# An encoder trunk on one core: combine, norm and Fourier mixer as one stage in token order, with the channel transform folded into the weight

### What is the reference?

```python
x = x + hier_moe(...)                       # layer 0: y_assign = yb[dest] * gate, two per token, added to x
h = rmsnorm(x, norm_mix[1])
x = x + fourier_mixer(h, w_fourier[0])
h = rmsnorm(x, norm_ffn[1])

def fourier_mixer(h, w_f):                  # 4 groups of 256 channels, 1024 tokens
    b, s, d = h.shape
    hg = h.astype(jnp.float32).reshape(b, s, FOURIER_GROUPS, FOURIER_GROUP_DIM)
    f = jnp.fft.fft2(hg, axes=(1, 3), norm='ortho').real
    return f.reshape(b, s, d).astype(h.dtype) @ w_f
```

### What was edited?

It does three things.

1. `combine`, `norm_transpose` and `fourier` of layer 1 become one stage, `combine_fourier`. It works on pairs of mirrored tiles as their expert rows arrive: VectorE combines, norms, takes sum and difference of the pair and folds the mirrored channels of each group, which leaves 128 channels per group and no transposes; TensorE accumulates the cosine and sine transforms of the tokens over the four pairs.
2. The channel transform is applied to the weight instead of to the data. `route` of layer 0 computes the transformed weight in 8 units of 128 x 1024 (4 float32 matmuls and 2 subtracting matmuls each), splits each unit into a high and a low fp32r part on ScalarE, and stores both in HBM (8 MB in all). `norm_transpose` of layer 0 asks for the raw weight (4 MB) behind the expert weights.
3. The last product runs as three fp32r passes (high x high, high x low, low x high) per group of channels instead of a float32 matmul.

The diff, cut:

```diff
--- before.py
+++ after.py
@@ norm_transpose, SyncE, after the expert weights are asked for @@
+                if fourier_weights is not None:
+                    fourier_weights.load(sp)
@@ route @@
+                if fw is not None:
+                    for u in range(2 * GROUPS_F):
+                        sp.wait_ge(fhr, u + 1)
+                        sp.dma_start(g.fourier_rows[u % 2, 0, :, u // 2, :], fh[:, u % 2, :].bitcast(F32)).then_inc(fst[u % 2], 16)
+                        sp.wait_ge(flr, u + 1)
+                        sp.dma_start(g.fourier_rows[u % 2, 1, :, u // 2, :], fl[:, u % 2, :].bitcast(F32)).then_inc(fst[u % 2], 16)
+                    for n in range(2):
+                        sp.wait_ge(fst[n], 32 * GROUPS_F)
...
+                def fourier_unit(u):
+                    wait(pe, flr, u - 1)
+                    gr = u // 2
+                    for half in range(2):
+                        n = slice(half * HALF, (half + 1) * HALF)
+                        for k in range(2):
+                            last = nc.tensor.matmul(unit_ps(u)[:, half, :], fw.ch[:, u % 2, k, :], fw.w[:, k, gr, n], start=k == 0, stop=k == 1)
+                    last.then_inc(fm, 1)
+                def fourier_rest(u):
+                    pe.wait_ge(fhr, u + 1)
+                    for half in range(2):
+                        last = nc.tensor.matmul(unit_ps(u)[:, half, :], fw.nident[:], fh[:, u % 2, half * HALF:(half + 1) * HALF], start=False, stop=True,
+                                                skip_group_check=True)
+                    last.then_inc(fsub, 1)
+                if fw is not None:
+                    pe.wait_ge(fw.ready, 4)
+                    fourier_unit(0)
+                    fourier_unit(1)
+                    fourier_rest(0)
+                    fourier_unit(2)
+                    fourier_rest(1)
                 pe.wait_ge(ch, 1)
-                ranks = g.ps[:, 1, 0:T * EXPERTS]
+                ranks = g.ps[:, 0, 0:T * EXPERTS]
...
+                if fw is not None:
+                    for u in (3, 4):
+                        fourier_unit(u)
+                        fourier_rest(u - 1)
...
+                if fw is not None:
+                    for u in range(5, 2 * GROUPS_F):
+                        fourier_unit(u)
+                        fourier_rest(u - 1)
+                    fourier_rest(2 * GROUPS_F - 1)
...
+                def fourier_hi(u):
+                    act.wait_ge(fm, u + 1)
+                    wait(act, fst[u % 2], 32 * (u // 2))
+                    nc.scalar.activation(fh[:, u % 2, :], unit_ps(u).rearrange("p a n -> p (a n)"), ACT.Copy).then_inc(fhr, 1)
+                def fourier_lo(u):
+                    act.wait_ge(fsub, u + 1)
+                    nc.scalar.activation(fl[:, u % 2, :], unit_ps(u).rearrange("p a n -> p (a n)"), ACT.Copy).then_inc(flr, 1)
+                if fw is not None:
+                    fourier_hi(0)
                 act.wait_ge(gd, 1)
                 nc.scalar.activation(ge[:], ge[:], ACT.Exp).then_inc(ge_r, 1)
+                if fw is not None:
+                    fourier_lo(0)
+                    fourier_hi(1)
                 act.wait_ge(gd, 2)
                 nc.scalar.activation(de[:], de[:], ACT.Exp).then_inc(ge_r, 1)
+                if fw is not None:
+                    fourier_lo(1)
+                    for u in range(2, 2 * GROUPS_F):
+                        fourier_hi(u)
+                        fourier_lo(u)
+            @block.gpsimd
+            def _(pool):
+                if fw is not None:
+                    fw.prepare(pool)
@@ new @@
+class FourierWeights:
...
+    def load(self, sp):
+        io = self.g.io
+        dch = io["c_dft_channels"]
+        pairs = [(self.raw[:], dch[0:P, :]), (self.ch[:, 0, 0, :], dch[0:P, 0:P]), (self.ch[1:P, 0, 1, :], dch[1:P, 0:P]),
+                 (self.ch[0:1, 0, 1, :], dch[P:P + 1, 0:P])]
+        for gr in range(GROUPS_F):
+            pairs += [(self.w[:, 0, gr, :], io["w_fourier_direct"][gr]), (self.w[1:P, 1, gr, :], io["w_fourier_mirror"][gr][1:P, :]),
+                      (self.w[0:1, 1, gr, :], io["w_fourier_128"][gr:gr + 1, :])]
+        for dst, src in pairs:
+            sp.dma_start(dst, src).then_inc(self.loaded, 16)
+        self.n = len(pairs)
+    def prepare(self, pool):
+        G = self.nc.gpsimd
+        pool.wait_ge(self.loaded, 16 * self.n)
+        G.tensor_copy(self.ch[:, 1, 0, 1:P], self.raw[:, P + 1:2 * P]).then_inc(self.ready, 1)
+        G.tensor_scalar(self.ch[:, 1, 1, 1:P], self.raw[:, P + 1:2 * P], -1.0, None, ALU.mult).then_inc(self.ready, 1)
+        G.tensor_scalar(self.ch[:, 1, :, 0], self.raw[:, P:P + 1].to_broadcast([P, 2]), 0.5, None, ALU.mult).then_inc(self.ready, 1)
+        G.tensor_scalar(self.nident[:], self.g.ident[:], -1.0, None, ALU.mult).then_inc(self.ready, 1)
+def combine_fourier(nc, g, layer):
...
@@ combine_fourier, SyncE (BUF = 4; tiles = 0, 4, 1, 5, 2, 6, 3, 7) @@
+                for n, t in enumerate(tiles[:BUF]):
+                    sp.dma_start(yg[:, n, :, :], yv[t]).then_inc(gt[n], 16)
+                sp.dma_start(gb[:], io["norm_mix"][1].partition_broadcast(P)).then_inc(gl, 16)
+                sp.dma_start(alt[:], io["c_alternating"]).then_inc(tl, 16)
                 sp.dma_start(ct[:], io["c_cos_tokens"].rearrange("(a p) n -> p a n", p=P)).then_inc(tl, 16)
                 sp.dma_start(st[:], io["c_sin_tokens"].rearrange("(a p) n -> p a n", p=P)).then_inc(tl, 16)
+                for n in range(BUF, T):
+                    sp.wait_ge(ad, n - BUF + 1)
+                    sp.dma_start(yg[:, n % BUF, :, :], yv[tiles[n]]).then_inc(gt[n % BUF], 16)
+                for d in range(2):
+                    for part in range(2):
+                        sp.dma_start(w[:, d, part, :, :].bitcast(F32), g.fourier_rows[d, part]).then_inc(wl, 16)
@@ combine_fourier, TensorE @@
+                for a in range(4):
+                    pe.wait_ge(fo, 2 * a + 1)
+                    pe.wait_ge(sp128, a + 2)
+                    for gr in range(NG):
+                        nc.tensor.matmul(g.ps[:, 5, 4 * a + gr:4 * a + gr + 1], ee[:, a % 2, gr, :], ct[:, a, HALF:HALF + 1], start=True, stop=True)
+                    nc.tensor.matmul(g.ps[0:SPECIAL, 5, 32 + a:33 + a], e128[:, a % 2, :], ct[:, a, HALF:HALF + 1], start=True, stop=True).then_inc(zr, 1)
+                    for gr in range(NG):
+                        ins = nc.tensor.matmul(g.ps[:, gr, :], ee[:, a % 2, gr, :], ct[:, a, 0:HALF], start=False, stop=a == 3)
+                        if a == 3:
+                            ins.then_inc(vr, 1)
+                    ins = nc.tensor.matmul(g.ps[0:SPECIAL, 4, :], e128[:, a % 2, :], ct[:, a, 0:HALF], start=False, stop=a == 3)
+                    if a == 3:
+                        ins.then_inc(vr, 1)
                     else:
+                        ins.then_inc(used, 1)
+                    pe.wait_ge(fo, 2 * a + 2)
+                    for gr in range(2):
+                        ins = nc.tensor.matmul(g.ps[:, 6 + gr, :], oo[:, a, gr, :], st[:, a, :], start=a == 0, stop=a == 3)
+                        if a == 3:
+                            ins.then_inc(ur, 1)
+                pe.wait_ge(zc, 2)
+                for gr, bank in ((2, 5), (3, 4)):
+                    if gr == 3:
+                        pe.wait_ge(nh, 1)
+                        pe.wait_ge(nl, 1)
+                    for a in range(4):
+                        ins = nc.tensor.matmul(g.ps[:, bank, :], oo[:, a, gr, :], st[:, a, :], start=a == 0, stop=a == 3)
+                    ins.then_inc(ur, 1)
+                def product(bank, parts, d, part, special):
                     for half in range(2):
                         n = slice(half * HALF, (half + 1) * HALF)
                         for gr in range(NG):
+                            for m, (b, c) in enumerate(((0, 0), (0, 1), (1, 0))):
+                                last = nc.tensor.matmul(g.ps[:, bank + half, :], parts[:, b, gr, part], w[:, d, c, gr, n], start=gr == 0 and m == 0,
+                                                        stop=not special and gr == NG - 1 and m == 2)
+                        if special:
+                            last = nc.tensor.matmul(g.ps[:, bank + half, :], vs[:, part], ws[:, n], start=False, stop=True)
                     return last
+                pe.wait_ge(wl, 64)
+                pe.wait_ge(wsl, 48)
+                pe.wait_ge(vh, NG)
+                pe.wait_ge(vl, NG)
                 for t in range(4):
                     bank = 4 * (t % 2)
+                    if t == 1:
+                        pe.wait_ge(uh, NG)
+                        pe.wait_ge(ul, NG)
+                    wait(pe, xa, t - 1)
+                    product(bank, vt, 0, cols(t), True).then_inc(xr, 1)
+                    if t == 0:
+                        pe.wait_ge(uh, 3)
+                        pe.wait_ge(ul, 3)
+                        pe.wait_ge(uh, NG)
```

(198 more changed lines are left out.)

112 lines of the change are left out of this document (58 added, 54 removed).

### Where does the old version spend its time?

The page is one execution under the profiler, slowest core; times in us unless marked ns, Lnnn a source line. Parts: engine busy times, 40 slices in busy tenths (PEclk is TensorE's granted clock), DMA queues, the critical chain, the costliest instruction groups (busy, mean ns, idle before and its releaser), DMA issues. The chain is left out here.

```text
span 1940.7 us, 22199 instructions
## 1 busy us (share of the span) xinstructions
PE 1547.5 (80%) x7103; PEld 1149.1 (59%) x7103; DVE 1069.5 (55%) x1508; ACT 733.2 (38%) x1173; POOL 503.7 (26%) x488
## 2 busy tenths in 40 slices
PE   4996883888889868961999999808997199999980
PEld 3885553777868666841776666506434176676650
DVE  5534993465555553135666766454023567767754
ACT  4333222363636362021555555312003155555530
POOL 2003772121212100011243444204001123443430
PEclk9998886999999888995999999958898599999995
DMA  4100002010100013052799999443005169999956
GB/s 154 45 24 1 1 0 64 1 33 1 33 0 22 1 55 120 1 209 80 261 352 362 355 360 353 188 189 136 0 0 209 75 234 356 365 362 359 352 207 265
DMA packets 84455, 300.04 MB, mean 155 GB/s; under 512 B 22647, under 2 KB 40608, under 8 KB 57765
## 3 DMA queue, kind: packets, MB, share of 16 engines
q1 hardware_dynamic: 62789, 248.82, 34.2%
q0 software_dynamic: 19296, 33.60, 4.6%
q10 hardware_dynamic: 2304, 16.78, 2.1%
HBM read 289.69 MB, written 46.14 MB: 173 GB/s over the span
## 5 line engine op out<-in xcount | busy, mean ns | idle before, releaser
L88 DVE TENSOR_TENSOR w_lo_e<-w_raw,w_hi_e 128x2048 fp32r<-128x2048 f32 x128 | 292.5, 2293 | 111.4 <-ACT w_hi_e L1489 111.4
L1489 ACT ACTIVATE w_hi_e<-w_raw 128x2048 fp32r<-128x2048 f32 x128 | 244.2, 1917 | 103.0 <-DMA w_raw<-in_expert_w 58.1
L1452 PE MATMUL ps<-w,hiddenT_e 128*128 128x512 f32 x512 | 234.8, 602 | 9.6 <-DVE hiddenT_e L1537 9.6
L1471 PE MATMUL ps<-w_hi_e,xT_hi_e 128*128 128x512 f32 x512 | 207.0, 404 | 0.0
L1471 PE MATMUL ps<-w_hi_e,xT_lo_e 128*128 128x512 f32 x512 | 201.2, 393 | 0.0
L1471 PE MATMUL ps<-w_lo_e,xT_hi_e 128*128 128x512 f32 x512 | 200.9, 392 | 0.0
L1452 PEld LDWEIGHTS ps<-w,hiddenT_e 128*128 128x128 f32 x512 | 98.4, 193 | 109.5 <-issue 104.7
L1399 POOL DMA_INDIRECT y_rows<-y_block_e,scatter_rows_e x64 | 65.1, 1018 | 347.6 <-DVE y_block_e L1542 328.8
L88 DVE TENSOR_TENSOR xT_lo_e<-ps,xT_hi_e 128x512 fp32r<-128x512 f32 x132 | 85.0, 686 | 81.4 <-ACT xT_hi_e L1495 81.4
L1394 POOL COPY scatter_rows_e<-slot_y 128x1 int32 (+1 forms) x64 | 113.4, 1772 | 5.9 <-issue 5.9
L1500 ACT ACTIVATE y_block_e<-ps 128x512 f32<-128x512 f32 x64 | 38.2, 597 | 194.1 <-PE ps L1452 194.1
(11 more groups left out here) (299 smaller groups left out, 3157.5 us busy)
## 6 DMA issues: line engine op xcount, KB each, us to landing
w_raw<-in_expert_w SPq DMA_DIRECT2D x128, 1024.0 KB, 12.1
w<-in_expert_w SPq DMA_DIRECT2D x64, 1024.0 KB, 8.9
y_by_token<-y_rows ACTq DMA_DIRECT2D x16, 1024.0 KB, 8.3
h_rows<-h_ffn SPq DMA_DIRECT2D x16, 512.0 KB, 13.0
w_ssd_raw<-in_w_in SPq DMA_DIRECT2D x5, 1024.0 KB, 5.8
w_qkv_raw<-in_w_in SPq DMA_DIRECT2D x9, 512.0 KB
mixed<-in_x SPq DMA_DIRECT2D x8, 512.0 KB, 9.7
w_out_raw<-in_w_out SPq DMA_DIRECT2D x8, 512.0 KB, 3.5
```

Source lines behind the costliest of these rows:

```text
L88: return e.tensor_tensor(out=out, in0=a, in1=b, op=op)
L1452: last = nc.tensor.matmul(g.ps[:, 5 + half, :], hT[:, j, :], w2s[:, s, j, half * HALF:(half + 1) * HALF], start=j == 0, stop=j == 1)
L1471: last = nc.tensor.matmul(g.ps[:, s, :], a[:, s, j, :], b[:, s, :, j, :], start=j == 0 and n == 0, stop=j == KT - 1 and n == 2)
L1489: nc.scalar.activation(wh[:, s, n, :, :], raw[:, s, n, :, :], ACT.Copy).then_inc(whr, 1)
```

### What were the times without the change?

| what | before |
|---|---|
| time, median of 3 runs (us) | 1941.26 (1938.75 to 1941.66) |
| span of the profiled execution (us) | 1940.7 |
| TensorE matmuls, busy (us, share) | 1547.5 (80%) |
| VectorE, busy (us, share) | 1069.5 (55%) |
| ScalarE, busy (us, share) | 733.2 (38%) |
| HBM read, written (MB) | 289.69, 46.14 |

### Faster or slower?

Slower: a run takes 1.8% more time than it did.

| what | before | after |
|---|---|---|
| time, median (us) | 1941.46 (4 runs, 1938.75 to 1945.73) | 1977.01 (4 runs, 1975.94 to 1979.46) |
| ratio to before, 95% interval | | 1.0176 (1.0158 to 1.0194) |
| span of the profiled execution (us) | 1940.7 | 1974.8 |
| TensorE matmuls, busy (us) | 1547.5 | 1528.9 |
| VectorE, busy (us) | 1069.5 | 1074.1 |

What follows compares the result with a forecast made beforehand. The prediction took a serial chain of stages (188.5 us) to set the end where the change acts. The new stage at 122 us saves 66, less 19 for layer 0 routing: 47 saved, about 1895 us (1877 to 1915, 8 in 10).

Steps and rivals of the forecast that it cites:

- A serial chain: Layer 1, first combine to last add: 188.5 us of stages without overlap, so savings count in full; 66 us less predicted.
- VectorE part of the new stage: Fused stage of layer 1: combine 20.2 us, norms and folds 27, hand-overs 3, wait for the gain 6; 56 us.
- TensorE's tail of 15 matmuls behind the last fold, 14 us, and the last product, 51 us: End of the fused stage: float32 matmuls at 0.9 us each, then nine parts of 24 to 26 fp32r passes, formerly about 77 us.
- The routing costs 15 us for the last three of the eight weight units: Layer 0 routing: five units fit into VectorE waits; three (12 us) plus last split and store (3 us) delay the experts.
- a lowered clock: Layer 0 routing: granted clock of 0.5 in that slice; shares a 4 us allowance with the late raw weight.
- the raw weight arriving late: Layer 0 routing: late loads of the untransformed weight; shares a 4 us allowance with the lowered clock.
- The strongest way to be slower: Clock stays at half: weight units cost 33 us more, last product 51 more, near 1978 us; slower overall given 0.03.

### Why was the prediction wrong?

The prediction was 1895 us (1877 to 1915), and faster with a chance of 0.96; the kernel takes 1977.01 us, 1.8% slower. The main cause is the shape of the requests that load the raw weight in the norm stage of layer 0. Four of them have 127 rows (508 KB each), and while one moves alone (885 to 903 us), the 16 DMA engines together run at 26 GB/s and are busy for about one sixteenth of their time; at that rate one takes about 20 us, an estimate. SyncE, the engine that asks for the transfers, sits for 9.85 to 20.25 us at each of the one-row requests right behind them, comes to the barrier of the stage 68.8 us late, and every engine waits for it. With the 127 rows asked for as 112 and 15, and nothing else changed, the kernel took 1901.75 us (ratio to before 0.9799, 0.9782 to 0.9816), inside the predicted range. With the mirrored weight of the kernel before split into requests of 127 rows and one, that kernel rose from 1942.09 to 1985.90 us. The Trainium skill's page "DMA: Bandwidth & Descriptors" says under "Why a DMA increments its semaphore by 16 and not by 1" that a hardware-generated DMA uses the largest number of engines up to 16 that divides the size of the slowest dimension (here the rows) on both sides, one for 127 partitions; the trace agrees, with a share of 6.5% of 16 engines.

Point by point:

- *A serial chain, and all that is saved in it counts.* Right. The stretch from the first combine to the last add fell from 188.5 to 119.0 us, and without the weight work in layer 0 the kernel took 1876.54 us, 65.6 us less than before; the prediction had 66. That the two agree so closely is partly luck: from the last copy of the experts to the end of the last add the trace shows 60.4 us less (144.4 instead of 204.8), and the runs of that kernel lie between 1874.62 and 1881.57 us.
- *VectorE part of the new stage, 56 us with a wait for the gain of 6 us.* Nearly right. The combines and folds took 48.3 us (1383.73 to 1431.99). The first combine came 9.1 us later after the last expert copy than before (25.4 us instead of 16.3), as its wait for the gain lies behind 4 MB of expert rows. That makes 57.4 us.
- *TensorE's tail of 15 matmuls behind the last fold, 14 us, and the last product, 51 us.* Nearly right: 16.9 us from the last fold to the first pass of the product (1431.99 to 1448.86), and 52.5 us for the nine parts (to 1501.37). The 15 matmuls, with ten short passes ahead of them, took 13.5 us, but TensorE came to them 3.3 us after the last fold (1435.32): its first eight passes of the stage had taken 7.16 us and it worked without a gap from then on, with a granted clock of 0.65 from 1384 to 1432 us. The fp32r passes came 0.23 us apart.
- *The routing costs 15 us for the last three of the eight weight units, which run behind its one-hot product, and 4 us for a lowered clock and for the raw weight arriving late.* Here the prediction failed. "The raw weight arriving late" was a share of 4 us; the loads cost 68.8 us before the routing starts, and 75.3 us in all (1977.01 less 1901.75). The loads had no term of their own, and the shapes of the requests in the diff, rows 1 to 127, were not read as a cost. The rest of this term was too small as well, though five units did fit into the waits of the routing's chain on VectorE: with the loads spread (as 112 and 15 rows), the first and last step of the chain were 26.2 us apart (875.00 to 901.22), before 27.3 us. With them spread, the routing took 57.8 us from the request for its biases to the first split of an expert weight, 23.9 more than the 33.9 before: VectorE waited 5 us longer for the router biases (8.28 instead of 3.36) and 20 us longer for the last units and their store (22.94 instead of 2.90), where the prediction had 15. The last three units took 19.2 us (898.55 to 917.72) instead of 12: the first ran slower (5.38 us for its eight passes), and the others came 5.28 us apart instead of 4.1, with a wait of 1.11 us for ScalarE's split in each.
- *The strongest way to be slower: the clock stays at half in the weight units and in the last product, about 1978 us.* The number came within 1 us by luck, as the mechanism did not happen. The granted clock was 1.00 of 2.4 GHz in the last product, and 0.85 in the routing from 936 to 999 us. With the loads spread the granted clock of the routing was 0.90, and only two groups of passes of the weight units were slower: the first 16 took 8.83 us and eight behind the one-hot product 5.38 us, where eight take 3.70 at the upper level. That is about 3 us and not 33, an estimate from these rows.

The kernel is slower because the 75 us that the 127-row loads cost outweigh what is otherwise a gain of 40 us: 65.6 us from the fused stage less 25.2 us of weight work.

### What carries over to other kernels?

Read the first dimension of each request in a diff before its bytes: a cut like `1:P`, made to put one special row aside, turned 508 KB from a transfer of about 1.5 us (an estimate, 508 KB at the 350 GB/s of the expert stages) into one of about 20 us. Split such a range into a part that is a multiple of 16 rows and a rest, as the 112 and 15 rows did here (other splits were not tried), or load all 128 rows and write the special row afterwards (the second way was not tried). When every stage ends with a barrier, the engine that only asks for transfers can be the one that all wait for, so look at its queue when all engines are idle together.

### What did the runs show of the hardware?

- Transfers that run at the rate of one DMA engine can hold the queue of requests, and not only their data is late. In the changed kernel SyncE sat for 9.85 to 20.25 us at requests of 4 KB behind the 127-row ones; the same requests took 0.25 to 0.54 us when the rows were split. One request of 128 rows between them was held for 6.94 us. Moving the loads behind the stores of the normed tokens did not free the barrier (SyncE asked for the router biases at 940.85 us, and the kernel took 1984.65 us). Which limit of the queue holds it was not tried.
- A rest of 15 rows is cheap to ask for: the requests of 112 and of 15 rows took 0.91 to 1.00 us together on SyncE for three of the four groups, and 4.14 us for the other. How fast the 15 rows alone move was not measured.
